# Block sums on VectorE, gates among the last retention steps, and overlapped stage joints in a hybrid decoder block

### Which function is being tuned?

```python
# block-sparse attention, 8 heads of 128, blocks of 256 keys
gate = q . mean(k_block)                      # for past blocks
_, idx = lax.top_k(gate, 3)                   # three past blocks, and the own block causally
p = softmax(concat([q.k[idx]*scale + bias, q.k_own*scale + bias]))
ya = (p @ v) @ w_attn_br
# retention, 8 heads, key 128, value 256, chunks of 128
state = chunk_decay * state + (k * k_decay).T @ v
yr = ((q k.T * decay) @ v + (q * q_decay) @ state)
yr = (group_norm(yr) * silu(gr)) @ w_ret_br
merged = sigmoid(ga) * ya + sigmoid(gb) * yr
x = x + gate1 * (merged @ w_o)
# gated MLP with a causal depthwise convolution of width 3
u = conv(norm2(x) @ w_up); val, gt = split(u)
x = x + gate2 * ((silu(gt) * val) @ w_down)
```

### What was edited?

**Attention.** The mask matmuls, `e16`, `nmT` and its transposes go. The PV matmuls run block by block (`nb`, two key tiles), each block's sum for the unit's three query tiles in a bank of its own, 6 and 7 in turn. VectorE multiplies the block's sum with a column of `sel` (1 where the block is chosen, else 0) and adds it to `acc` in SBUF (`block`). Square sums, gates, modulation columns and the transposed output share bank 3.

**Retention and merge.** `CORE_AT` moves the core steps of heads 1 to 7 to later quarters. Head 7's core is written with the six `ga` pieces of the first group and three of its `gb` pieces between its steps (`END`); the other three `gb` pieces follow `ya`. z is loaded in two parts, the first 14 of 16 rows when head 6 is stored. SP loads the rotary tables of the next head ahead of the store of z.

**Joints.** The first two token tiles of `w_o` share each slab pair (`WO_STEPS`); w_up begins with four pieces that do not need the last token tile; w_down waits for the act columns that its slab needs; the last store of y is split in eight. The convolution's weights move to another place and are loaded before `w_o`. ScalarE's table loads written by hand (L876, L879, L896, L958, L997, L1010, L1022, L1053, L1055) go, and the compiler places them.

```diff
+def block_tiles(z, nb):
+    return [(jj, t, min(2 * nb + 1, 8 + t)) for jj, t in enumerate(TILES[z % 3]) if 2 * nb <= 8 + t]
...
-    work = [(jj, t, kt) for jj, t in enumerate(TILES[(x - 1) % 3]) for kt in range(9 + t)]
+    work = [(nb, jj, t, kt) for nb in range(8) for jj, t, last in block_tiles(x - 1, nb)
+            for kt in range(2 * nb, last + 1)]
...
+WO_STEPS = []
+for _pr in WO_ORDER:
+    WO_STEPS += [("w", 0, _pr)] + ([("n", 0, 0)] if _pr == WO_ORDER[3] else []) + [("w", 1, _pr)]
+WO_STEPS += [("n", 1, 0)]
+for _c in range(2, 9):
+    for _k, _pr in enumerate(WO_LAST if _c == 8 else WO_ORDER):
+        WO_STEPS += [("w", _c, _pr)] + ([("t", 0, 0)] if _c == 2 and _k == 0 else []) + (
+            [("t", _c - 1, 0)] if _k == 2 else [])
+    WO_STEPS += [("n", _c, 0)]
...
+END = []
+for _k in range(33):
+    END += [("c", _k)]
+    if _k in (1, 3, 5, 7) or 9 <= _k < 17:
+        END += [("ga", _k // 2 if _k < 9 else _k - 5)]
+    if _k in (17, 19, 21):
+        END += [("gb", (_k - 17) // 2)]
...
+CORE_AT = [0, 1, None, 2, 3, None, 4, 5, None, 6, 7, None, 8, None] + list(range(9, 27)) + [28, 29, 30, 31, 32, None]
...
-                    nb = kt // 2
-                    mlo = lo if nb < 4 else max(lo, 2 + 256 * (nb - 3))
                     if x % 6 == 0 and j == 0:
-                        t.wait_ge(*at("nmT", pair, 1))
-                        if pair == 0:
-                            t.wait_ge(*at("e16",))
+                        t.wait_ge(*at("qkn", pair, 13))
                     p = claim("L", x, kt, bank=4 + n_l % 2)
                     n_l += 1
-                    ins = t.matmul(p[:, 0:b - lo], kn[pair % 2][:, hl, kt * 128:(kt + 1) * 128],
-                                   qn[pair % 2][:, hl, lo:b], start=True, stop=mlo >= b)
-                    if mlo < b:
-                        ins = t.matmul(p[:, mlo - lo:b - lo], e16[0:16, hl * 8 + nb, :], nmT[pair % 2][0:16, mlo:b],
-                                       start=False, stop=True)
-                    ins.then_inc(*tick(PE, "mm", "L", x, kt))
+                    t.matmul(p[:, 0:b - lo], kn[pair % 2][:, hl, kt * 128:(kt + 1) * 128], qn[pair % 2][:, hl, lo:b],
+                             start=True, stop=True).then_inc(*tick(PE, "mm", "L", x, kt))
                 if 1 <= x <= 24 and j >= 1:
                     z = x - 1
                     pair, hl, a = z // 6, z // 3 % 2, UNITS[z % 3][0]
-                    if j == 1:
-                        claim("O", z, bank=6)
-                        if z % 6 == 0:
-                            t.wait_ge(*at("va", pair, 7))
-                    for jj, tl, kt in pv_part(x, j):
+                    if j == 1 and z % 6 == 0:
+                        t.wait_ge(*at("va", pair, 7))
+                    for nb, jj, tl, kt in pv_part(x, j):
                         c0, c1 = tile_cols(tl)
-                        if kt == 0:
-                            t.wait_ge(*at("exp", z, 8 + tl))
-                        ins = t.matmul(ps[6][0:c1 - c0, jj * 129:(jj + 1) * 129], pT[z % 2][:, kt, c0 - a:c1 - a],
-                                       va[pair % 2][:, kt, hl, :], start=kt == 0, stop=kt == 8 + tl)
-                    if j == unit_steps(x) - 1:
-                        ins.then_inc(*tick(PE, "mm", "O", z))
+                        if kt == 2 * nb and jj == block_tiles(z, nb)[0][0]:
+                            p_o = claim("O", z, nb, bank=6 + n_o % 2)
+                            n_o += 1
+                            t.wait_ge(*at("exp", z, block_end(z, nb)[3]))
+                        ins = t.matmul(p_o[0:c1 - c0, jj * 129:(jj + 1) * 129], pT[z % 2][:, kt, c0 - a:c1 - a],
+                                       va[pair % 2][:, kt, hl, :], start=kt == 2 * nb, stop=kt == min(2 * nb + 1, 8 + tl))
+                        if (nb, jj, tl, kt) == block_end(z, nb):
+                            ins.then_inc(*tick(PE, "mm", "O", z, nb))
...
-                    p = claim("yT", z, bank=7)
+                    p = claim("yT", z, bank=3)
...
+            sla, na = slab("w_in", 0, NKC, 9216)
+            slb = None
+            for what, k in END:
+                if what == "c":
+                    core_step(7, k)
+                elif what == "ga":
+                    i, half = divmod(k, 2)
+                    m, g = PARTS[i]
+                    if half == 0:
+                        p = claim("ga", 0, i, bank=i % 3)
+                    for kc in range(half * 8, half * 8 + 8):
+                        ins = t.matmul(ps[i % 3][:, 0:342], sla[:, kc, m * 128:(m + 1) * 128],
+                                       hO[:, kc, g * 342:(g + 1) * 342], start=kc == 0, stop=kc == NKC - 1)
+                    if half:
+                        ins.then_inc(*tick(PE, "mm", "ga", 0, i, also=[("used", na)] if i == 5 else []))
+                else:
+                    if slb is None:
+                        slb, nb = slab("w_in", 0, NKC, 11264)
+                    gate_piece("gb", 0, k, slb, nb, bank=k)
...
+                    for i in range(3, 6):
+                        gate_piece("gb", 0, i, slb, nb, bank=i + 1)
+                    banks.turn = 7
+                    t.wait_ge(*at("s_rep", 15))
...
+            for what, c, pr in WO_STEPS:
+                m, c0, _ = TOKENS[c]
+                if what == "w":
+                    p = claim("wo", c, pr, bank=wo_bank(c, pr))
...
+                    if (m, g) == (0, 0) and key == "v":
+                        slv, nv = slab("w_up", 0, NKC, fp * 256)
+                        if fp == 0:
+                            t.wait_ge(*at("h2T", 6, 11))
+                            t.wait_ge(*at("h2a", 6, 15))
+                            t.wait_ge(*at("h2halo",))
+                    if (m, key, g) == (0, "g", 0):
+                        slg, ng = slab("w_up", 0, NKC, FFN + fp * 256)
+                    if fp == 0 and k == 4:
+                        x2_transpose(8)
+                        banks.turn = 4
+                        t.wait_ge(*at("h2T", 8, 11))
+                        t.wait_ge(*at("h2a", 8, 15))
...
+                    sl, n = (slv, nv) if key == "v" else (slg, ng)
+                    o0, w = CONV[g]
+                    proj(claim("up", fp * 2 + m, key, g, bank=k if fp == 0 and k < 4 else None)[:, 0:w + 2], sl, m,
+                         lambda kc: h2O[:, kc, o0:o0 + w + 2]).then_inc(
+                        *tick(PE, "mm", "up", fp * 2 + m, key, g, also=[("used", n)] if m == 1 and g == 2 else []))
-            t.wait_ge(*at("actT", 43))
             for dg in range(8):
                 for k0, nk in ((0, 16), (16, 16), (32, 12)):
                     sl, n = slab("w_down", k0 * 128, nk, dg * 256)
+                    if dg == 0:
+                        t.wait_ge(*at("actT", k0 + nk - 1))
...
-            a.preload_act_table(AF.Silu)
...
-            a.preload_act_table(AF.Sqrt)
...
-            a.preload_act_table_set("natural_log_exp_and_others")
...
+            def block(z, nb):
+                pair, hl = z // 6, z // 3 % 2
+                p, free = got("O", z, nb)
+                v.wait_ge(*at("mm", "O", z, nb))
+                v.wait_ge(*prior(DVE))
+                tiles = block_tiles(z, nb)
+                for jj, tl, _ in tiles:
+                    n = 2 if tl < 0 else 128
+                    part, total = p[0:n, jj * 129:(jj + 1) * 129], acc[0:n, jj, :]
+                    m = sel[pair % 2][:, max(0, 2 * tl) + hl, nb:nb + 1]
+                    name = tick(DVE, "acc", z, nb, jj, also=[free] if jj == tiles[-1][0] else [])
+                    if tl < 0 and nb == 0:
+                        v.tensor_copy(total, part).then_inc(*name)
+                    elif nb == 0:
+                        v.tensor_scalar(total, part, m, None, ALU.mult).then_inc(*name)
+                    elif tl < 0 or nb == 4 + tl // 2:
+                        v.tensor_tensor(total, part, total, ALU.add).then_inc(*name)
+                    else:
+                        v.scalar_tensor_tensor(total, part, m, total, ALU.mult, ALU.add).then_inc(*name)
...
+                    for nb in [w[0] for w in pv_part(x, j) if w == block_end(z, w[0])]:
+                        block(z, nb)
...
+                v.tensor_scalar(sel[pair % 2], nm, 1.0, 0.0, ALU.add, ALU.max).then_inc(*tick(DVE, "sel", pair))
...
+            s.wait_ge(*at("mm", "rp", 7, 14))
+            s.wait_ge(*at("zst", 6))
+            s.dma_start(out=zT[:, 0:14, 2:1026], in_=zTs[0:14].rearrange("a p t -> p a t")).then_inc(*land("zTl", 0))
             store_z(s, 7)
             s.wait_ge(*at("zst", 7))
-            s.dma_start(out=zT[:, :, 2:1026], in_=zTs.rearrange("a p t -> p a t")).then_inc(*land("zTl"))
+            s.dma_start(out=zT[:, 14:16, 2:1026], in_=zTs[14:16].rearrange("a p t -> p a t")).then_inc(*land("zTl", 1))
...
-            store_y(s, 7)
+            for c in range(8):
+                s.wait_ge(*at("y", 7, c))
```

(25 more changed lines are left out.)

300 lines of the change are left out of this document (154 added, 146 removed).

### What does the profiler show before the change?

The page is one execution under the profiler, slowest core; times in us unless marked ns, Lnnn a source line. Parts: engine busy times, 40 slices in busy tenths (PEclk is TensorE's granted clock), DMA queues, the critical chain, the costliest instruction groups (busy, mean ns, idle before and its releaser), DMA issues.

```text
span 2861.8 us, 52705 instructions; the slowest of 8 cores (2842.2 to 2861.8 us)
## 1 busy us (share of the span) xinstructions
PE 2626.9 (92%) x20848; PEld 1869.8 (65%) x20848; DVE 1093.0 (38%) x2281; ACT 803.7 (28%) x1519; POOL 103.7 (4%) x198
## 2 busy tenths in 40 slices
PE   2358999999999999996999998989999999999999
PEld 1336555564677777774666666966666666668888
DVE  2332323323155555553211213555555555531111
ACT  3422545443322222222011011543333333310000
POOL 0000000000000000000000000000000000000000
PEclk9999999998999999997999999999999999999999
DMA  8975414043133444435555556354454535456562
GB/s 198 217 128 102 76 33 89 19 90 74 42 94 95 98 98 99 94 81 112 110 98 94 100 93 146 135 128 87 85 97 79 99 66 104 74 115 135 121 133 74
DMA packets 70884, 287.08 MB, mean 100 GB/s; under 512 B 7266, under 2 KB 33250, under 8 KB 44018
## 3 DMA queue, kind: packets, MB, share of 16 engines
q0 software_dynamic: 27824, 195.15, 38.3%
q1 hardware_dynamic: 42820, 88.56, 9.7%
HBM read 457.84 MB, written 20.97 MB: 167 GB/s over the span
## 4 chain that ended last, share of the span: by engine, by line
PE 83%; DMA 10%; DVE 4%; issue 2%; ACT 1%; SPq 0%; DVEq 0%; ACTq 0%; POOLq 0%
PE ps L522 33%; PE ps L752 11%; PE ps L858 11%; PE ps L824 4%; PE ps L646 4%; PE ps L650 4%; PE ps L758 4%; DMA A<-xw 2%; PE ps L596 2%; PE ps L582 2%; DMA slab<-w_up 2%; DMA slab<-w_ada 2%; DMA hT<-zTs 1%; PE ps L579 1%; PE ps L654 1%
## 5 line engine op out<-in xcount | busy, mean ns | idle before, releaser
L522 PE MATMUL ps<-hT,slab 128*128 128x343 bf16 (+2 forms) x6528 | 961.6, 310 | 18.6 <-DMA slab<-w_up 6.3
L522 PEld LDWEIGHTS ps<-hT,slab 128*128 128x128 bf16 x6528 | 634.8, 97 | 342.8 <-issue 21.2
L752 PE MATMUL ps<-slab,hT 128*128 128x256 bf16 x3072 | 356.5, 273 | 0.0
L752 PEld LDWEIGHTS ps<-slab,hT 128*128 128x128 bf16 x3072 | 296.3, 98 | 36.0 <-issue 2.2
L858 PE MATMUL ps<-slab,A 128*128 128x256 bf16 x2816 | 309.5, 274 | 5.1 <-DVE A L1441 5.1
L858 PEld LDWEIGHTS ps<-slab,A 128*128 128x128 bf16 x2816 | 276.4, 98 | 38.3 <-issue 5.4
L1071 ACT ACTIVATE hT<-ps,hT 128x341 f32<-128x341 f32 (+1 forms) x264 | 167.7, 636 | 435.0 <-PE ps L522 363.4
L1457 DVE SCALAR_TENSOR_TENSOR hT<-ps,hT 128x341 f32<-128x341 f32 (+1 forms) x264 | 151.2, 573 | 256.6 <-ACT hT L1071 256.6
L915 ACT ACTIVATE A<-ps,C 128x384 bf16<-128x384 f32 (+3 forms) x264 | 139.3, 528 | 198.7 <-PE ps L582 197.7
L1460 DVE SCALAR_TENSOR_TENSOR hT<-ps,hT 128x341 f32<-128x341 f32 (+1 forms) x264 | 151.2, 573 | 28.9 <-DVE hT L1457 1.8
L1020 ACT ACTIVATE A<-ps 128x342 f32<-128x342 f32 x96 | 43.9, 457 | 349.1 <-PE ps L522 349.1
(11 more groups left out here) (171 smaller groups left out, 2494.7 us busy)
## 6 DMA issues: line engine op xcount, KB each, us to landing
slab<-w_ada POOLq DMA_DIRECT2D x48, 1024.0 KB, 14.4
slab<-w_in POOLq DMA_DIRECT2D x44, 1024.0 KB, 9.1
slab<-w_up POOLq DMA_DIRECT2D x44, 1024.0 KB, 8.7
A<-xw SPq DMA_DIRECT2D x16, 1024.0 KB, 15.1
A<-rot SPq DMA_DIRECT2D x32, 512.0 KB, 5.5
slab<-w_down POOLq DMA_DIRECT2D x16, 1024.0 KB, 10.4
A<-rot SPq DMA_DIRECT2D x24, 342.0 KB, 4.2
slab<-w_kq POOLq DMA_DIRECT2D x8, 1024.0 KB, 8.3
```

Of the source, the lines that this page charges most:

```text
L522: i = t.matmul(out, sl[:, kc, m * 128:(m + 1) * 128], rhs(kc), start=kc == 0, stop=kc == nk - 1)
L752: ins = t.matmul(p[:, u * 256:(u + 1) * 256], h_tile(2 * g + u + (8 if what == "g" else 0), kc), sl[:, kc, :], start=kc == 0, stop=kc == N ...
```

### What were the times without the change?

| | us |
|---|---|
| median of 3 runs (lowest to highest) | 2868.78 (2864.63 to 2869.62) |
| the profiled execution, its own time | 2863.36 |
| its span, first to last instruction of the slowest core | 2861.8 |
| spans of the eight cores | 2842.2 to 2861.8 |
| TensorE busy | 2626.9 (92%) |
| VectorE busy | 1093.0 (38%) |
| ScalarE busy | 803.7 (28%) |

### Faster or slower?

Run time went down by 4.1%.

The changed kernel takes 2750.0 us (median; its runs lie between 2747.6 and 2752.1) where the kernel before took 2865.1 in the runs beside it: ratio 0.9594, 95% interval 0.9583 to 0.9605. That is 4% faster, 115 us. The forecast was 2728 with a range of 2700 to 2785, so the time lies in the range and 22 us above the forecast. One die sometimes runs slower, whatever the kernel, and such runs are left out of every time and ratio here.

A forecast was written before the change was run, and what follows sets the result against it. TensorE, through the order on its queue, was taken to set the time. Savings of 61.5 + 11 + 11 + 24 + 10 + 8 + 7 + 2 + 1 = 135.5 us from 2863.4 gave 2728 us, range 2700 to 2785.

The forecast's parts named there:

- The pair's floor of 104 us: Attention pair: 129 us less 23 for masks, 1 for mask transposes and 1 for the `ytm` wait.
- The rival that VectorE binds: Block sums cost 0.48 us or more each, a pair takes 122 us, kernel 2779 us; chance 0.16.
- The rival of the tables: Ln and Exp get separate tables, 112 loads cost 36 us a pair, kernel 2757 us; chance 0.06.
- ten steps and 11.4 quarters: TensorE work in a head's first unit, put at 14.5 us against 17 us for VectorE.
- the seven rotaries: VectorE work in the first retention head up to the last q column, put at 18 us.
- 108.5 us a pair: Attention pairs: forecast length for 129 us before, saving 3 x 20.5 = 61.5 us.
- wrong would be pairs above 115: Attention pairs: a sign set beforehand that would refute the forecast; pair stretches of 105 to 112 us were expected.
- The forecast's 4.5 us of loss: Attention pair: TensorE waits 4 us for a PV bank and 1 us for VectorE's copy in bank 3.
- so they land at 54: Before `yb`: two `w_o` slabs and the `w_ret_br` slab, 3.5 MB at 220 GB/s, land at 54 us.
- z is late anyway: Rival: slabs and z share DMA engines, `yb` starts no earlier than 66 us, 12 less saved, 2740 us; chance 0.12.
- The core's own end: Last retention head: its core ends at 34.5 us, where it took 31.1 before.

The follow-up runs named there:

- the four edits together: Changed kernel with modulation columns behind pieces 11 and 17, w_ret_br slab first, projection banks counting on, first head's rotaries cut in four: 2708.1 us, ratio 0.9455.
- four edits without any arithmetic: The four edits together with the first head's rotary parts one piece later: 2706.0 us, ratio 0.9437 to the kernel before; 44 us against the changed kernel.

### Why the prediction came near, and where it missed

**The sum.** The stages that gave less than forecast miss 36 us, and those that gave more make up 14 of them. That the total lies only 22 us off is in part luck: it is nearer than its parts.

**What held.** Without its mask a score takes 0.16 us up to the next start, which is 92 us of TensorE in all. The price of a step is shown by putting the masks back; the kernel then grew by 66 us and not 92, as waits went in their place. The pair's floor of 104 us holds too: 116.3 less gaps of 9.0 and 3.4 lost at half clock is 103.9. The wait before the state steps is 0.6 us, `w_o` gave 9.9 for 10, and the joint before w_down is gone. The rival that VectorE binds is out, since 10 us more work for VectorE cost a pair 2 to 3 us. The rival of the tables is out as well: 23 loads stand in the trace, where 24 were forecast, and none between an Ln and its Exp. The rule of the Trainium skill (ScalarE activation tables: per-element evaluation and per-set limits, Table sets in the compiler and the runtime), a load for the longest run that a set can serve, agrees with that: ScalarE loads no table between 188.6 and 721.2 us, where Ln and Exp alternate.

**Block sums, priced too high.** One sum takes 343 ns, and 346 was foreseen. But with the start of the next one it takes 0.26 to 0.29 us, not 0.36, as the second and third of a block, which wait for nothing, start before the one ahead has ended. VectorE is busy for 68 us of a pair, not 85, and the waits for block sums in the first units were short, under 1 us each. Two of the sums in this part are off, without weight: ten steps and 11.4 quarters make 13.9 us of TensorE by their own prices, not 14.5, and the seven rotaries 17 us, not 18.

**The pairs, 42.8 for 61.5.** This is the step that failed: "108.5 us a pair". By the prediction's own sign (wrong would be pairs above 115) the second pair, 116.3, counts as wrong. The forecast's 4.5 us of loss were put on VectorE, but the pair lost 12: 4.6 waiting for the third `w_ada` slab, 3.4 at half clock behind it, 2.2 at the joint, and some 2 in short waits. For the pairs the prediction costed TensorE and VectorE and left out POOL's queue, whose slab takes 10 us to land between the last k piece and the end of piece 9, and whose cover was made of masks. The 0.5 to 0.7 us that TensorE waited at that place in the kernel before were the sign that there was no cover to spare. With the ring's order and the joint mended, in the four edits together, the pairs take 103.4, 107.5 and 107.1: 7 to 8 of the second pair's 12 us came back, the rest are short waits.

**z, 13.5 for 24.** "so they land at 54" took 220 GB/s for three slabs. POOL came free at 38 us, as foreseen, but the w_ret_br slab landed at 62.6: 180 GB/s were moved for 24.6 us, 4.4 MB where 3.5 were counted. `yb` waited 10.8 us, and the stretch behind it began at half clock. The rival "z is late anyway" came near in size (12 less, and 10.5 were), but with another cause: z's second part had landed by 1273.3, 20 us before the slab, and with the slab ahead of the others in POOL's queue `yb` waits for nothing. The core's own end was right, 34.8 us (1230.5 to the store at 1265.3) for 34.5.

**First head, 6.1 for 11.** The k and q part took 53.7 (forecast 57, before 58.7), the v part 53.7 too (forecast 47.5, before 56.6): its TensorE work is 46 us, not 41, and TensorE is idle for another 7. The g pieces behind it took 1.7 more than before. Much of what is lost comes from rotaries ahead of block sums, 3 us at a time, with half clock behind (0.87 in the k and q part): cut in four, they give 6 us.

**More than forecast.** The heads gave 16.4 for 11: of a head's 73.3 us TensorE was idle for only 1.95, yet most heads became shorter by 2.43. With the state steps back in their old places all of it goes, so it is theirs; in what form the part beyond the idle time was lost stays open. w_up gave 21.1 for 15, since the diff also moved the wait for each second slab, which was overlooked. w_down's 4.5 for 2 holds the 2 us at half clock that had been counted to the joint before it.

### What carries over to other kernels?

When TensorE work goes out of a loop, list every load that is issued inside the loop by the last use of a buffer, and hold its landing time against the work that is left between issue and use; here two slabs in a queue cost more than the engine that had been feared. A wait on one engine is cheap to move when the order is the cause: four edits without any arithmetic took another 44 us. A gain at one joint can make a load late at the next, as with the rotary's table: look there again after each edit. Price small instructions by the start of the next one, and ask of each queue, the one that issues loads too, what stands ahead of the load that matters.

### What was not expected of the hardware?

A matmul on 16 rows between matmuls on 128 took 0.10 us more than its columns, and so did the one before it; on 128 rows with the same columns neither did. The clock after a gap wasn't the same for the same gap. At the end of the first of the three pairs TensorE waits 2.2 us for VectorE's copy in the changed kernel and in the one with masks on 16 rows; the stretch behind it, first in the one and then in the other:

```profile
378.50:382.50 4.00, 4.00 (x28) 2.19 (x27) 0.53 (x1) 0.96 (x2) 0.00 (x0) 1.00 0.93 190
```

```profile
399.20:402.30 3.10, 3.10 (x8) 1.11 (x9) 0.67 (x2) 0.00 (x0) 0.00 (x0) 0.50 1.04 194
```

The clock stays at 1.00, that is 2.4 GHz, in the first and falls to 0.50, 1.2 GHz, in the second. What decides it, no run tells.
